# Four weight chunks of the second layer's MLP multiplied unsplit, and the turned tile copied once in fp32

## The chip, the cores and the metric

The kernel runs on the 8 cores of one Trainium2 chip, each core with its own slice of the sequence and no exchange between cores. The metric is the device time of one execution in microseconds, that of the slowest core. TensorE (PE in the profile) multiplies, VectorE (DVE) and ScalarE (ACT) work elementwise, GpSimd (POOL) does little here, and SyncE (SP) issues the DMAs that bring weights from HBM.

## The reference, cut to what matters

Two layers of an encoder trunk are computed in fp32 over 1024 tokens of width 1024: retention in the first layer, sliding-window attention in the second, and behind each the same tail. The change lies in the second layer, in the step from the attention's output to the MLP's first product.

```python
x = layer_norm(alpha * x + h, ln_mix_g[i], ln_mix_b[i])      # h: the mixer's output
x = layer_norm(alpha * x + sq_relu_mlp(x, mlp_w1[i], mlp_w2[i]), ln_ffn_g[i], ln_ffn_b[i])
gate = jax.nn.sigmoid(x @ ple_w_gate[i])
x = x + gate * (p[i] @ ple_w_proj[i])
# sq_relu_mlp: jnp.square(jax.nn.relu(x @ w1)) @ w2, with w1 1024 x 4096 and w2 4096 x 1024
```

## The kernel before

**Chunks.** All weights are laid out as chunks of 128 x 1024 fp32 (512 KB) and brought in one fixed order, `CHUNKS`. SP issues one DMA per chunk (line 552), in that order, into a raw slot. `slot_plan` gives each chunk its slot in advance, and where the slot has been used before, SP first waits until the earlier chunk is given back (`released`, line 484). A chunk has one of two forms.

- A *split* chunk (`WEIGHTS`): ScalarE copies it as fp32r into the weight slot `wh` (the high part, line 1196), VectorE subtracts this from the raw chunk into `wl` (the low part, line 1560), and that gives the raw slot back. TensorE then makes three products per half chunk, high by high, high by low and low by high (`w_form`, lines 739, 742, 743). Six weight slots are left in the second layer.
- A *direct* chunk: TensorE multiplies the raw fp32 as it landed (`w_direct`, line 752). The trace shows two matmul records for each such product. The raw slot is given back by TensorE, with the first product of whatever chunk comes next (`release`).

`direct(chunk)` says which form a chunk has. In the second layer the attention's output weights (`swa_o`) and the gate's (`gate1`) are direct. The MLP's are split: up1, 32 chunks in eight jobs of four, and down1, 32 chunks behind them by turns.

**Queues.** Each engine has one instruction stream, written out by hand, and semaphores connect them. ScalarE and VectorE both call `split(n)` at chosen places. It makes the next parts up to chunk n of `WEIGHTS`, in order, and waits for each chunk's landing. So a split stands in line with the engine's other work. In the second layer's attention ScalarE's stream is

```python
            exps(2)
            split(first_up)
            turned_probs(1)
            heads_out(1)
            exps(3)
            turned_probs(2)
            split(first_up + 1)
```

and goes on with heads_out(2), turned_probs(3), split(first_up + 2), heads_out(3), split(first_up + 4). `first_up` is `NTH["up1", 0]` in both engines' streams. On VectorE, split(first_up) stands between scaled_probs(2) and scaled_probs(3). TensorE's stream there is turn_probs(1) (line 762), heads(1) (line 1044, which needs turned_probs(1)), turn_probs(2), swa_out(1, 0 and 1) (line 752), heads(2), turn_probs(3), swa_out(2, 0), heads(3) and the rest of swa_out.

**From attention to the MLP.** VectorE normalizes the attention's output in four quarters (`token_norm`). TensorE fills the time with unused matmuls (`keep_busy`, line 772) and turns each quarter (`turn_x`, line 762). ScalarE copies a turned quarter out of PSUM as fp32r, the high part of `xt1` (`turned`, line 1484), and VectorE subtracts that from PSUM for the low part (line 2052). Job 0 of up1 starts when the first quarter has both parts; the turns of the third and fourth quarters stand between its products. Job j from 1 on runs half its chunks, then the turn of the hidden tile of job j - 1, then the other half; behind it come four chunks of down1. Ahead of the gate at the end the same norm and turns follow, but ScalarE copies each quarter once, as fp32, into `x3t`, and the gate's chunks are multiplied raw.

Of the kernel before, what the change touches and what calls it, by code (L numbers as in the profile page):

```python
# [22 lines left out]
F32 = mybir.dt.float32  # L23
# [6 lines left out]
P = 128  # L30
# [54 lines left out]

def direct(chunk):

    return chunk[0] in ("w_o", "ple_w0", "gate0", "swa_kv", "swa_o", "gate1") or (chunk[0] == "up0" and chunk[1] < FIRST)


def chunk_plan():
# [209 lines left out]
def build(nc, given, out):  # L301
    ctx = ExitStack()
    with ctx:
# [86 lines left out]
        q_tok = wide("q_tok", 8 * D, [P, D])  # L390
        qw = wide("qw", 9 * D, [P, GROUPS, 2 * OWN])
        xt1 = wide("xt1", 8 * D, [P, KT, 2, OWN], F32R)
        x3t = wide("x3t", 8 * D, [P, KT, OWN])
        prob = wide("prob", 10 * D, [P, PROBS, 4, KEYS])
        hsq = wide("hsq", 10 * D, [P, 2, HALF])
        pt = wide("pt", 8 * D, [P, 2, 4 * KEYS])
# [33 lines left out]
        def sem(name):  # L430
            return ctx.enter_context(nc.semaphore(name))
# [31 lines left out]
        v_turned, q_out, qw_done = sem("v_turned"), sem("q_out"), sem("qw_done")  # L463
        max_done, exp_done, scale_done, pt_done, ot_done = (
            sem(n) for n in ("max_done", "exp_done", "scale_done", "pt_done", "ot_done"))
        acc_set, mv_done, sd_done, x_normed, xt_hi, xt_lo, rescaled = (
            sem(n) for n in ("acc_set", "mv_done", "sd_done", "x_normed", "xt_hi", "xt_lo", "rescaled"))
        hsq_done, ht_hi, ht_lo, gate_done, out_done, pp_done = (
            sem(n) for n in ("hsq_done", "ht_hi", "ht_lo", "gate_done", "out_done", "pp_done"))

# [173 lines left out]
        def _(pe):  # L644
# [87 lines left out]
            def w_form(b, chunks, left, begin=True, end=True, after={}):  # L732

                for c in range(chunks):
                    s = chunk()
                    for a in range(2):
                        xh_, xl_ = left(2 * c + a)
                        w_hi, w_lo = (w[s][:, a * HALF:(a + 1) * HALF] for w in (wh, wl))
                        first = pe.matmul(ps[:, b, :], xh_, w_hi, start=begin and c == a == 0, stop=False)  # L739
                        if a == 0:  # L740
                            first.then_inc(w_used, 1)
                        release(pe.matmul(ps[:, b, :], xh_, w_lo, start=False, stop=False))  # L742
                        mm = pe.matmul(ps[:, b, :], xl_, w_hi, start=False, stop=end and c == chunks - 1 and a == 1)  # L743
                        if 2 * c + a in after:
                            after[2 * c + a]()
                return mm
# [30 lines left out]
            def own(x, k):  # L777
                return x[:, k, 0, x.shape[3] - OWN:], x[:, k, 1, x.shape[3] - OWN:]
# [320 lines left out]
            def turn_x(name, first, c):  # L1099
                pe.wait_ge(x_normed, first + c + 1)  # L1100
                turn((name, c), [acc[:, c * Q + j * P:c * Q + (j + 1) * P] for j in range(Q // P)])

            def xt_ready(k):
                pe.wait_ge(xt_lo, k // (KT // QUARTERS) + 1)
                return own(xt1, k)

            def turned_ahead(name, first):

                for c in range(2):
# [2 lines left out]
            keep_busy(("x2_turn", 0), 11, idt)  # L1112
            turned_ahead("x2_turn", 0)
            b = bank(("up1", 0))
            w_form(b, 4, xt_ready, after={2 * c: lambda c=c: turn_x("x2_turn", 0, 2 + c) for c in range(2)}).then_inc(bank_full[b], 1)
            downs = [bank(("down1", c)) for c in range(2)]

            def turn_hidden(j):
# [3 lines left out]
            for j in range(1, UPS + 1):  # L1122

                if j < UPS:
                    b = bank(("up1", j))
                    w_form(b, 2, lambda k: own(xt1, k), end=False)
                    turn_hidden(j - 1)
                    w_form(b, 2, lambda k: own(xt1, KT // 2 + k), begin=False).then_inc(bank_full[b], 1)
                pe.wait_ge(ht_lo, j)
                for kp, c in [(0, 0), (0, 1), (1, 0), (1, 1)] if j < UPS else [(0, 0), (1, 0), (0, 1), (1, 1)]:  # L1130
                    mm = w_form(downs[c], 1, lambda k: own(h1, 4 * (j - 1) + 2 * kp + k),
                                begin=j == 1 and kp == 0, end=j == UPS and kp == 1)
                    if j == UPS and kp == 1:
                        mm.then_inc(bank_full[downs[c]], 1)
                    if (j, kp, c) == (UPS - 1, 0, 1):
                        turn_hidden(j)
# [1 line left out]
            turned_ahead("x3_turn", QUARTERS)  # L1138
            b = bank(("gate1", 0))
            for c in range(QUARTERS):  # L1140
                pe.wait_ge(xt_hi, QUARTERS + c + 1)
                mm = w_direct(b, lambda a: x3t[:, 2 * c + a, :], c == QUARTERS - 1, c == 0)
                if c < 2:
                    turn_x("x3_turn", QUARTERS, 2 + c)
# [15 lines left out]
        def _(act):  # L1160
# [290 lines left out]
                act.wait_ge(ot_done, g + 1)  # L1451
                act.sem_inc(free(job), 1)

            first_up = NTH["up1", 0]
            split(NTH["swa_q", 7])
            query(0)
            warm(ACT.Exp)
# [21 lines left out]

            def turned(name, parts):  # L1480
                for c in parts:
                    b, t = full(act, (name, c)), Q // P
                    dst = xt1[:, t * c:t * (c + 1), 0, :] if name == "x2_turn" else x3t[:, t * c:t * (c + 1), :]
                    act.activation(dst, ps[:, b, 0:Q].rearrange("p (a s) -> p a s", a=t), ACT.Copy).then_inc(xt_hi, 1)
                    if name == "x3_turn":
                        act.wait_ge(xt_hi, QUARTERS + c + 1)
                        act.sem_inc(free((name, c)), 1)

            split(NTH["up1", 1])
            warm(ACT.Sqrt)  # L1490
            root(0)
            turned("x2_turn", range(2))
            split(NTH["up1", 2])
            turned("x2_turn", range(2, QUARTERS))
            for j in range(UPS + 1):
                if j > 0:
                    if j < UPS:
                        split(NTH["up1", 4 * j + 3])
                    b = full(act, ("h_turn", j - 1))
                    if j - 1 in RAW_PARTS:  # L1500

                        act.wait_ge(raw_lo, SPLITS_UPTO[PART_LAST[j - 1]])
                    act.activation(h1[:, 4 * (j - 1):4 * j, 0, :], ps[:, b, :].rearrange("p (a s) -> p a s", a=4),
                                   ACT.Copy).then_inc(ht_hi, 1)
                if j < UPS:
                    job = ("up1", j)

                    if j == 0:
                        split(NTH["up1", 5])
                    elif j == UPS - 1:  # L1510
                        split(NTH["down1", 4 * j - 2])
                    else:
                        ahead(job)
                    b = full(act, job)
                    if j >= 2:

                        act.wait_ge(hsq_done, j - 1)
                    act.activation(relu1[:, j % 2, :], ps[:, b, :], ACT.Relu).then_inc(relu_done, 1)
                    if j == 0:

                        act.mul(acc[:], acc[:], ALPHA).then_inc(rescaled, 1)
                if j == UPS - 1:

                    split(NTH["down1", 4 * j - 1])
                elif 0 < j < UPS:
                    split(AHEAD[NTH["down1", 4 * j - 1]])
# [10 lines left out]
        def _(dv):  # L1537
# [432 lines left out]
            queries_out(0)  # L1970
            dv.wait_ge(late_in, 16 * LATE)

            first_up = NTH["up1", 0]

            def both(a, g):
                return a[:, :, g].unsqueeze(2).broadcast_to((P, 2, 2))
# [38 lines left out]
            scaled_probs(3)  # L2015
            split(first_up + 4)

            def token_norm(n, jobs, name, following):

# [23 lines left out]
                    dv.scalar_tensor_tensor(out=acc[:, q], in0=acc[:, q], scalar=rstd[:], in1=ln1[:, 2 * n + 1, q],  # L2045
                                            op0=ALU.mult, op1=ALU.add).then_inc(x_normed, 1)

                def lo(c):
                    job, t = (name, c), Q // P
                    b = full(dv, job)  # L2050
                    dv.wait_ge(xt_hi, c + 1)
                    dv.tensor_tensor(xt1[:, t * c:t * (c + 1), 1, :], ps[:, b, 0:Q].rearrange("p (a s) -> p a s", a=t),
                                     xt1[:, t * c:t * (c + 1), 0, :].bitcast(F32), ALU.subtract).then_inc(xt_lo, 1)
                    if c > 0:
                        given_back(c - 1)

                def given_back(c):
                    dv.wait_ge(xt_lo, c + 1)
                    dv.sem_inc(free((name, c)), 1)

                def part(c):
                    centred(c)
                    scaled(c, step[0])
# [4 lines left out]
                dv.wait_ge(sd_done, n + 1)  # L2068
                chain(dv.reciprocal(rstd[:], sd[:]))
                scaled(0, step[0] - 1)  # L2070
                if n > 0:
                    for c in range(1, QUARTERS):
                        part(c)
                    return
                part(1)
                lo(0)
                part(2)
                lo(1)
                split(following[0])
                part(3)  # L2080
                lo(2)
                split(following[1])
                lo(3)
                given_back(QUARTERS - 1)

            split(NTH["up1", 1])
            token_norm(0, [("swa_o", c) for c in range(2)], "x2_turn", [NTH["up1", 1], NTH["up1", 2]])
            for j in range(UPS + 1):
                if j > 0:
                    if j < UPS:  # L2090
# [31 lines left out]
                    split(AHEAD[NTH["down1", 4 * j - 1]])  # L2122
            split(len(WEIGHTS) - 1)
            dv.wait_ge(rescaled, 1)
            token_norm(1, [("down1", c) for c in range(2)], "x3_turn", [])
            for c, h in enumerate(GATES):
                dv.wait_ge(gate_done, c + 1)
                chain(dv.tensor_tensor(gate1[:, h], gate1[:, h], pp1[:, h], ALU.mult))
# [104 lines left out]
```

## Time and profile before

| | us |
|---|---|
| median of 3 runs | 672.6 |
| lowest and highest of them | 671.67, 729.38 |
| the profiled execution | 672.44 |
| its span, slowest core (core 1) | 670.7 |
| spans of the other cores | 666.7 to 668.9 |

The span goes from the first to the last instruction of the core; the time of the execution holds 1.7 us more around it. The rows that follow are of core 1 where nothing else is said. Times in a timeline are counted from the start of the core's span. On the page a "busy" TensorE includes modelled ends of matmuls, so in this document the distance from start to start is used where the price of a matmul is meant.

### The profile page before, as it was taken

How to read it: one execution, taken by the hardware profiler on the slowest of the kernel's cores; microseconds unless marked ns; L12 is line 12 of the kernel's file. 1: busy time of each engine (PE TensorE's matmuls, PEld its weight loads, DVE VectorE, ACT ScalarE, POOL GpSimd, SP SyncE). 2: the span in 40 equal slices, each digit the busy share in tenths (PEclk: the TensorE clock that was granted, in tenths of full speed). 3: DMA queues.
4: the chain of work that ended last, by engine and by line, in shares of the span. 5: the costliest groups of instructions: out<-in, count | busy, mean ns of one | idle time of the engine just before them, and what ended most of it. 6: DMA issues, size and time to landing. Idle time of an engine off the chain costs nothing.

```text
span 670.7 us, 10186 instructions; the slowest of 8 cores (666.7 to 670.7 us)
## 1 busy us (share of the span) xinstructions
PE 658.5 (98%) x3860; PEld 599.9 (89%) x3860; DVE 448.5 (67%) x687; ACT 326.2 (49%) x525; POOL 60.7 (9%) x76
## 2 busy tenths in 40 slices
PE   7999999999999999999999999999999999999998
PEld 6788888999999999999999999999999657888874
DVE  3564443588737786655678888666477767989882
ACT  4422221176625554304367665555255567777642
POOL 0065463400001000000200000000000000000000
PEclk9899999999999999999999999999999999999999
DMA  8924337177632755668984576877567987899980
GB/s 247 312 91 149 104 116 140 51 224 229 226 123 64 252 184 133 214 219 253 296 297 160 190 229 228 237 230 236 169 228 223 325 313 252 282 315 338 330 301 32
DMA packets 40641, 143.21 MB, mean 214 GB/s; under 512 B 4816, under 2 KB 5888, under 8 KB 40592
## 3 DMA queue, kind: packets, MB, share of 16 engines
q1 hardware_dynamic: 38304, 135.55, 62.8%
q0 software_dynamic: 2288, 7.00, 4.2%
q8 instruction: 31, 0.51, 0.3%
q14 instruction: 18, 0.15, 0.1%
HBM read 141.22 MB, written 1.31 MB: 213 GB/s over the span
## 4 chain that ended last, share of the span: by engine, by line
PE 91%; DVE 4%; DMA 2%; issue 1%; ACT 1%; POOL 1%; SPq 0%; DVEq 0%; ACTq 0%
PE ps L722 22%; PE ps L697 12%; PE ps L726 10%; PE ps L739 5%; PE ps L743 5%; PE ps L742 5%; PE ps L824 4%; PE ps L829 4%; PE ps L828 4%; PE ps L871 3%; PE ps L875 3%; PE ps L874 3%; PE ps L752 3%; DMA raw<-in_x_feat 2%; PE ps L855 2%
## 5 line engine op out<-in xcount | busy, mean ns | idle before, releaser
L1560 DVE TENSOR_TENSOR wl<-raw,wh 128x1024 fp32r<-128x1024 f32 x112 | 138.5, 1250 | 32.7 <-ACT wh L1196 31.9
L1196 ACT ACTIVATE wh<-raw 128x1024 fp32r<-128x1024 f32 x112 | 117.0, 1055 | 87.2 <-PE ps L722 70.5
L722 PE MATMUL ps<-xw,wh 128*128 128x384 f32 x376 | 108.0, 360 | 1.4 <-DVE wl L1560 1.4
L726 PE MATMUL ps<-xw,wl 128*128 128x192 f32 x376 | 94.2, 250 | 0.0
L722 PEld LDWEIGHTS ps<-xw,wh 128*128 128x128 f32 x376 | 70.5, 188 | 1.7 <-issue 1.6
L726 PEld LDWEIGHTS ps<-xw,wl 128*128 128x128 f32 x376 | 71.8, 191 | 0.2
L722 PE MATMUL ps<-h,wh 128*128 128x384 f32 x216 | 62.4, 361 | 0.0
L726 PE MATMUL ps<-h,wl 128*128 128x192 f32 x216 | 54.5, 252 | 0.0
L824 PE MATMUL ps<-xs,wh 128*128 128x512 f32 x126 | 51.0, 404 | 3.1 <-DVE xs L1560 2.7
L829 PE MATMUL ps<-xs,wl 128*128 128x512 f32 x126 | 50.2, 399 | 0.0
L828 PE MATMUL ps<-xs,wh 128*128 128x512 f32 x126 | 50.2, 398 | 0.0
L726 PEld LDWEIGHTS ps<-h,wl 128*128 128x128 f32 x216 | 41.3, 191 | 0.0
L722 PEld LDWEIGHTS ps<-h,wh 128*128 128x128 f32 x216 | 40.5, 188 | 0.0
L824 PEld LDWEIGHTS ps<-xs,wh 128*128 128x128 f32 x126 | 24.1, 191 | 9.8 <-DVE xs L1560 3.1
L829 PEld LDWEIGHTS ps<-xs,wl 128*128 128x128 f32 x126 | 24.0, 190 | 5.7
L828 PEld LDWEIGHTS ps<-xs,wh 128*128 128x128 f32 x126 | 24.2, 192 | 5.5
L1210 ACT ACTIVATE lo_half<-ps 128x192 f32<-128x192 f32 x40 | 13.0, 327 | 23.5 <-PE ps L726 23.5
L871 PE MATMUL ps<-dec,wh 128*128 128x384 f32 x72 | 24.1, 335 | 0.0
L875 PE MATMUL ps<-dec,wl 128*128 128x384 f32 x72 | 23.8, 331 | 0.0
L874 PE MATMUL ps<-dec,wh 128*128 128x384 f32 x72 | 23.8, 330 | 0.0
L739 PE MATMUL ps<-wh,xt 128*128 128x512 f32 x54 | 22.1, 409 | 0.9 <-DVE wl L1560 0.6
L739 PE MATMUL ps<-wh,h 128*128 128x512 f32 x54 | 21.5, 398 | 0.4 <-DVE wl L1560 0.2
(348 smaller groups left out, 1494.4 us busy)
## 6 DMA issues: line engine op xcount, KB each, us to landing
raw<-in_down SPq DMA_DIRECT2D x41, 512.0 KB, 4.8
raw<-in_up SPq DMA_DIRECT2D x35, 512.0 KB, 6.5
raw<-in_w_g SPq DMA_DIRECT2D x16, 512.0 KB, 4.6
raw<-in_x_tok SPq DMA_DIRECT2D x16, 512.0 KB, 4.9
raw<-in_w_v SPq DMA_DIRECT2D x16, 512.0 KB, 4.5
raw_window<-in_up SPq DMA_DIRECT2D x9, 512.0 KB, 6.2
raw_window<-in_down SPq DMA_DIRECT2D x9, 512.0 KB, 8.6
raw<-in_w_q SPq DMA_DIRECT2D x8, 512.0 KB, 6.4
```

The lines of the kernel that those rows point to most:

```text
L697: mm = pe.matmul(ps[:, b, 0:columns], w[:, k % KT * P:(k % KT + 1) * P], right(k), start=k == 0, stop=end)
L722: first = pe.matmul(ps[:, b, 0:2 * WIN], wh[s][:, w], x, start=k == 0, stop=False)
L726: mm = pe.matmul(ps[:, b, WIN:2 * WIN], wl[s][:, w], x[:, 0], start=False, stop=k == chunks * KT - 1)
L739: first = pe.matmul(ps[:, b, :], xh_, w_hi, start=begin and c == a == 0, stop=False)
L824: first = pe.matmul(ps[:, b, :], wh[s][:, w], xs[:, 0, k, cut], start=k == 0, stop=False)
L828: pe.matmul(ps[:, b, :], wh[s][:, w], xs[:, 1, k, cut], start=False, stop=False)
L829: mm = pe.matmul(ps[:, b, :], wl[s][:, w], xs[:, 0, k, cut], start=False, stop=k == KT - 1)
L871: first = pe.matmul(to, wh[s][:, w], hi, start=j == 0, stop=False)
L874: pe.matmul(to, wh[s][:, w], lo, start=False, stop=False)
L875: mm = pe.matmul(to, wl[s][:, w], hi, start=False, stop=j == JT - 1)
L1196: act.activation(wh[slot][:], raw[r][:], ACT.Copy).then_inc(raw_hi, 1)
L1560: dv.tensor_tensor(lo, src, hi.bitcast(F32), ALU.subtract).then_inc(raw_lo, 1)
```

## The change

Chunks 0 to 3 of up1, the whole of job 0, become direct chunks. Both engines' `first_up` becomes `NTH["up1", 4]`, so that the same five calls of `split` in the attention now make chunks 4 to 7 of up1 and chunk 0 of down1; one more, down1's chunk 1, is made behind the norm. ScalarE copies each turned quarter once, as fp32, into a new tile `x2t` and gives the bank back itself. Job 0 multiplies this tile with the raw chunks. For jobs 1 to 7, ScalarE then makes the high part of `xt1` with one copy of all of `x2t`, and VectorE the low part with one subtraction; job 1 waits for that. The raw slots of the four chunks are now given back by TensorE. The turned tile ahead of the gate is handled as before, under a new semaphore.

```diff
 def direct(chunk):
-    return chunk[0] in ("w_o", "ple_w0", "gate0", "swa_kv", "swa_o", "gate1") or (chunk[0] == "up0" and chunk[1] < FIRST)
+    return chunk[0] in ("w_o", "ple_w0", "gate0", "swa_kv", "swa_o", "gate1") or (chunk[0] == "up0" and chunk[1] < FIRST) or (
+        chunk[0] == "up1" and chunk[1] < 4)
...
-        x3t = wide("x3t", 8 * D, [P, KT, OWN])
+        x2t, x3t = wide("x2t", 13 * D, [P, KT, OWN]), wide("x3t", 8 * D, [P, KT, OWN])
...
             b = bank(("up1", 0))
-            w_form(b, 4, xt_ready, after={2 * c: lambda c=c: turn_x("x2_turn", 0, 2 + c) for c in range(2)}).then_inc(bank_full[b], 1)
+            for c in range(QUARTERS):
+                pe.wait_ge(xt_out, c + 1)
+                mm = w_direct(b, lambda a: x2t[:, 2 * c + a, :], c == QUARTERS - 1, c == 0)
+                if c < 2:
+                    turn_x("x2_turn", 0, 2 + c)
+            mm.then_inc(bank_full[b], 1)
...
                 if j < UPS:
                     b = bank(("up1", j))
+                    pe.wait_ge(xt_lo, 1)
                     w_form(b, 2, lambda k: own(xt1, k), end=False)
...
-            first_up = NTH["up1", 0]
+            first_up = NTH["up1", 4]
...
-            split(NTH["up1", 1])
             warm(ACT.Sqrt)
             root(0)
-            turned("x2_turn", range(2))
-            split(NTH["up1", 2])
-            turned("x2_turn", range(2, QUARTERS))
+            turned("x2_turn", range(QUARTERS))
+            act.activation(xt1[:, :, 0, :], x2t[:], ACT.Copy).then_inc(xt_hi, 1)
+            split(NTH["down1", 1])
...
-            first_up = NTH["up1", 0]
+            first_up = NTH["up1", 4]
...
-                part(1)
-                lo(0)
-                part(2)
-                lo(1)
-                split(following[0])
-                part(3)
-                lo(2)
-                split(following[1])
-                lo(3)
-                given_back(QUARTERS - 1)
-
-            split(NTH["up1", 1])
-            token_norm(0, [("swa_o", c) for c in range(2)], "x2_turn", [NTH["up1", 1], NTH["up1", 2]])
+                for c in range(1, QUARTERS):
+                    part(c)
+
+            token_norm(0, [("swa_o", c) for c in range(2)])
+            dv.wait_ge(xt_hi, 1)
+            dv.tensor_tensor(xt1[:, :, 1, :], x2t[:], xt1[:, :, 0, :].bitcast(F32), ALU.subtract).then_inc(xt_lo, 1)
+            split(NTH["down1", 1])
```

## Rows read from the trace of the kernel before

**Rows 1.** Part 1 of the page: busy time, share of the span, instructions.

```profile
PE 658.5 (98%) x3860; PEld 599.9 (89%) x3860; DVE 448.5 (67%) x687; ACT 326.2 (49%) x525; POOL 60.7 (9%) x76
```

**Rows 2.** Part 4 of the page: the chain that ended last, by engine.

```profile
PE 91%; DVE 4%; DMA 2%; issue 1%; ACT 1%; POOL 1%; SPq 0%; DVEq 0%; ACTq 0%
```

**Rows 3.** Timeline of ScalarE in attention: start, length in us; idle in brackets.

```profile
534.45 0.19 ACT L1435 ACTIVATE per_row<-per_row 128x4 f32<-128x4 f32 x1
534.54 1.04 ACT L1196 ACTIVATE wh<-raw 128x1024 fp32r<-128x1024 f32 x1
535.49 0.57 ACT L1443 ACTIVATE pt<-ps 128x512 f32<-128x512 f32 x1
```

**Rows 4.** Timeline of TensorE in the same stretch.

```profile
534.58 0.60 PE L762 MATMUL ps<-idt,prob 128*128 128x128 f32 x4
536.16 0.69 PE L1044 MATMUL ps<-pt,vn 128*64 128x64 f32 x16 [0.99 <-issue]
537.11 0.66 PE L762 MATMUL ps<-idt,prob 128*128 128x128 f32 x4 [0.27 <-DVE prob L2004]
537.60 3.60 PE L752 MATMUL ps<-raw_far,ot 128*128 128x512 f32 x8
```

**Rows 5.** Line 552, the DMA issue of ("up1", 4) alone, with its landing.

```profile
L552 SPq DMA_DIRECT2D raw_part<-in_up x1: 1433/1433/1433, 520.2 to 520.2; - x1
...
DMA to landing us min/median/max: 19.6/19.6/19.6
```

**Rows 6.** Busy time by stretch: PE, PEld, DVE, ACT, POOL, granted clock, DMA share, GB/s.

```profile
526.00:546.00 20.00, 18.45 (x136) 11.33 (x136) 12.93 (x32) 13.46 (x43) 0.00 (x0) 1.00 1.00 357
```

**Rows 7.** Timeline of core 4's ScalarE, the same copy as in rows 3.

```profile
531.02 1.04 ACT L1196 ACTIVATE wh<-raw 128x1024 fp32r<-128x1024 f32 x1
```

**Rows 8.** Core 4's DMA issue of ("up1", 4), with its landing.

```profile
L552 SPq DMA_DIRECT2D raw_part<-in_up x1: 736/736/736, 515.7 to 515.7; - x1
...
DMA to landing us min/median/max: 18.2/18.2/18.2
```

**Rows 9.** Timeline of TensorE from the turns to job 1 of up1.

```profile
553.32 0.44 PE L762 MATMUL ps<-idt,acc 128*128 128x128 f32 x2 [0.39 <-DVE acc L2045]
554.01 0.47 PE L739 MATMUL ps<-wh,xt 128*128 128x512 f32 x1 [0.26 <-DVE xt L2052]
...
560.23 0.39 PE L739 MATMUL ps<-wh,xt 128*128 128x512 f32 x1
...
563.01 0.60 PE L762 MATMUL ps<-idt,hsq 128*128 128x128 f32 x4
564.23 0.50 PE L739 MATMUL ps<-wh,xt 128*128 128x512 f32 x1 [0.62 <-DVE wl L1560]
```

**Rows 10.** Timeline of TensorE in the gate stage.

```profile
652.99 0.44 PE L762 MATMUL ps<-idt,acc 128*128 128x128 f32 x2 [0.34 <-DVE acc L2045]
653.26 1.88 PE L752 MATMUL ps<-raw_far,x3t 128*128 128x512 f32 x4
...
657.14 3.60 PE L752 MATMUL ps<-raw,x3t 128*128 128x512 f32 x8
660.58 1.45 PE L1152 MATMUL ps<-raw,x3t 128*128 128x384 f32 x4
```

**Rows 11.** Timeline of TensorE early in the span.

```profile
17.27 0.80 PE L824 MATMUL ps<-xs,wh 128*128 128x512 f32 x1 [2.66 <-DVE xs L1560]
...
20.41 0.39 PE L828 MATMUL ps<-xs,wh 128*128 128x512 f32 x1
```

**Rows 12.** The two stretches around it; the granted clock is the third number from the end.

```profile
15.00:18.00 3.00, 0.72 (x2) 0.64 (x3) 2.00 (x2) 2.64 (x3) 0.00 (x0) 0.83 1.00 328
18.00:21.00 3.00, 3.00 (x10) 2.36 (x9) 2.84 (x3) 1.50 (x2) 0.00 (x0) 0.60 1.05 294
```

**Rows 13.** Part 5 of the page: the two halves of a split.

```profile
L1560 DVE TENSOR_TENSOR wl<-raw,wh 128x1024 fp32r<-128x1024 f32 x112 | 138.5, 1250 | 32.7 <-ACT wh L1196 31.9
L1196 ACT ACTIVATE wh<-raw 128x1024 fp32r<-128x1024 f32 x112 | 117.0, 1055 | 87.2 <-PE ps L722 70.5
```

More of the change, by code:

```diff
@@ L465, in build @@
             sem(n) for n in ("max_done", "exp_done", "scale_done", "pt_done", "ot_done"))
-        acc_set, mv_done, sd_done, x_normed, xt_hi, xt_lo, rescaled = (
-            sem(n) for n in ("acc_set", "mv_done", "sd_done", "x_normed", "xt_hi", "xt_lo", "rescaled"))
+        acc_set, mv_done, sd_done, x_normed, xt_out, xt_hi, xt_lo, rescaled = (
+            sem(n) for n in ("acc_set", "mv_done", "sd_done", "x_normed", "xt_out", "xt_hi", "xt_lo", "rescaled"))
         hsq_done, ht_hi, ht_lo, gate_done, out_done, pp_done = (
@@ L1101, in turn_x @@
                 turn((name, c), [acc[:, c * Q + j * P:c * Q + (j + 1) * P] for j in range(Q // P)])
-            def xt_ready(k):
-                pe.wait_ge(xt_lo, k // (KT // QUARTERS) + 1)
-                return own(xt1, k)
             def turned_ahead(name, first):
@@ L1140, in _ @@
             for c in range(QUARTERS):
-                pe.wait_ge(xt_hi, QUARTERS + c + 1)
+                pe.wait_ge(xt_out, QUARTERS + c + 1)
                 mm = w_direct(b, lambda a: x3t[:, 2 * c + a, :], c == QUARTERS - 1, c == 0)
@@ L1481, in turned @@
                 for c in parts:
[L1482 to L1487, printed above, removed]
-            split(NTH["up1", 1])
+                    n, t = QUARTERS * (name == "x3_turn") + c, Q // P
+                    dst = (x2t if name == "x2_turn" else x3t)[:, t * c:t * (c + 1), :]
+                    act.activation(dst, ps[:, full(act, (name, c)), 0:Q].rearrange("p (a s) -> p a s", a=t),
+                                   ACT.Copy).then_inc(xt_out, 1)
+                    act.wait_ge(xt_out, n + 1)
+                    act.sem_inc(free((name, c)), 1)
             warm(ACT.Sqrt)
             root(0)
-            turned("x2_turn", range(2))
-            split(NTH["up1", 2])
-            turned("x2_turn", range(2, QUARTERS))
+            turned("x2_turn", range(QUARTERS))
+            act.activation(xt1[:, :, 0, :], x2t[:], ACT.Copy).then_inc(xt_hi, 1)
+            split(NTH["down1", 1])
             for j in range(UPS + 1):
@@ L1500, in _ @@
                     if j - 1 in RAW_PARTS:
-                        act.wait_ge(raw_lo, SPLITS_UPTO[PART_LAST[j - 1]])
+                        released(act, PART_LAST[j - 1])
                     act.activation(h1[:, 4 * (j - 1):4 * j, 0, :], ps[:, b, :].rearrange("p (a s) -> p a s", a=4),
@@ L2016, in _, with token_norm @@
             split(first_up + 4)
-            def token_norm(n, jobs, name, following):
+            def token_norm(n, jobs):
                 for c, job in enumerate(jobs):
@@ L2046, in scaled @@
                                             op0=ALU.mult, op1=ALU.add).then_inc(x_normed, 1)
[L2048 to L2059, printed above, removed]
                 def part(c):
@@ L2070, in token_norm @@
                 scaled(0, step[0] - 1)
[L2071 to L2074, printed above, removed]
-                part(1)
-                lo(0)
-                part(2)
-                lo(1)
-                split(following[0])
-                part(3)
-                lo(2)
-                split(following[1])
-                lo(3)
-                given_back(QUARTERS - 1)
-            split(NTH["up1", 1])
-            token_norm(0, [("swa_o", c) for c in range(2)], "x2_turn", [NTH["up1", 1], NTH["up1", 2]])
+                for c in range(1, QUARTERS):
[4 more added lines that the diff above has]
+            split(NTH["down1", 1])
             for j in range(UPS + 1):
@@ L2124, in _ @@
             dv.wait_ge(rescaled, 1)
-            token_norm(1, [("down1", c) for c in range(2)], "x3_turn", [])
+            token_norm(1, [("down1", c) for c in range(2)])
             for c, h in enumerate(GATES):
```

## The prediction

> **What bounds the kernel now.** I read the page first. TensorE is busy for 98% of the span [rows 1], and the chain that ended last runs on it for 91% [rows 2]. So an edit is worth what it does to TensorE's in-order queue: work added there, or a wait put ahead of work there, goes to the end, while time saved on VectorE or ScalarE counts only where TensorE waits for it. Next I read the timelines of ScalarE and TensorE around the second layer's attention, because the diff moves a line there that is easily overlooked: `first_up`, the first weight chunk that ScalarE splits while attention runs, becomes ("up1", 4) instead of ("up1", 0). Then come the landing times of those chunks, the start of the MLP, and for the price of a raw chunk the gate stage at the end, which already multiplies raw chunks by a turned fp32 tile in just the loop that up1 gets. The profiled execution took 672.44 us against a median of 672.6 us, so its sum can be set beside the median as it is.
>
> **The change, part by part.**
>
> *ScalarE's queue in attention.* After exps(2), `split(first_up)` copies one chunk and only then come turned_probs(1), heads_out(1) and exps(3). Today the chunk is ("up1", 0). Its copy starts at 534.54 us with no idle time ahead of it, straight behind the last small activation at 534.45, and turned_probs(1) follows at 535.49 [rows 3]. In the changed kernel the loop passes over the four direct chunks and waits for ("up1", 4). All five chunks stand in the same SP queue in the same order, with the same releases up to there, so ("up1", 4) should land when it does now: issued at 520.2 and landed 19.6 us later [rows 5], at 539.8 us. It cannot come much earlier, as the DMA engines' mean share is 1.00 at 357 GB/s from 526 to 546 us [rows 6]. So ScalarE, and behind it turned_probs(1), waits 539.8 - 534.54 = 5.26 us. TensorE needs that tile for heads(1): it starts at 536.16, already after 0.99 us of idle time, and everything behind it is in order [rows 4]. One small credit: turn_probs(2) waited 0.27 us for VectorE [rows 4], whose scaled_probs(2) stands ahead of its own split and is done by then. Cost: +5.26 - 0.27 = +4.99 us. The waits differ by core: on core 4 the copy starts at 531.02 [rows 7] and the chunk lands 18.2 us after 515.7 [rows 8], a wait of 2.9 us. I take core 1's, since the slowest core sets the time, and keep 2.9 as the low end. VectorE waits in the same split; behind it is scaled_probs(3), which needs exps(3) anyway, so this adds nothing.
>
> *TensorE's clock.* The idle time ahead of heads(1) grows from 0.99 to about 6.2 us. This execution shows what an idle stretch can do: on core 1, after 2.66 us without matmuls, the one at 17.27 us takes 0.80 us, and the granted clock is 0.83 in 15 to 18 us and 0.60 in 18 to 21 [rows 11, 12], so part of the time at the lower level of 1.2 GHz. The seven matmuls from 17.27 to 20.41 take 3.14 us; at full clock two split chunks, 12 such matmuls, take 563.01 - 560.23 = 2.78 us [rows 9], 0.232 us each, so seven would take 1.62. The loss was 1.5 us. I expect the clock to fall here and take +1.5, with bounds of 0 and twice that. The products behind heads(1) keep TensorE continuously busy (3.60 us of swa_out [rows 4]), so the loss is on the path. The Trainium skill, TensorE: Matmul & The Clock Gate, section What's actually happening, says that "the default state is throttled, and activity releases the throttle"; the trace's fall after idling agrees, and this speaks against the change.
>
> *The first up job, raw.* Today up1's job 0 runs from 554.01 to the first matmul of job 1 at 560.23, 6.22 us with two turns inside [rows 9]. The gate stage's first job is the changed form exactly: four raw chunks and two turns, from 653.26 to 660.58, 7.32 us [rows 10]. So +1.10 us. High end: swa_out's raw chunks take 3.60 us for two [rows 4], which gives +1.4. The Trainium skill, FP8 and Floating Point Precision, section TensorE Precision Notes, counts four passes through the array for true fp32; set against the three products of the split, 8 further passes of 0.232 us would cost 1.86 instead of 1.10. The gate stage's rows say less than that, so the row decides.
>
> *The start of the first up job.* Today its first matmul comes 554.01 - 553.32 = 0.69 us after the turn of the second quarter begins, because it waits for VectorE's low part of the first quarter (0.26 idle) [rows 9]. In the gate stage, which waits for ScalarE's copy only, the same distance is 0.27 us [rows 10]. So -0.42 us.
>
> *The low part for jobs 1 to 7.* One copy and one subtraction over all eight tiles now stand ahead of job 1. After the last turn the gate stage has two raw chunks, 660.58 - 657.14 = 3.44 us [rows 10]. In that time ScalarE does a quarter's copy (at most the 0.57 of a copy twice as wide [rows 3]) and a 128x1024 copy (1.06), and VectorE a 128x1024 subtraction (1.25) [rows 13]: 2.9 us. Cover is left, some 0.5 us; without it the cost would be a few tenths. I take 0.
>
> *A wait that goes.* The second half of up1's job 1 waited 0.62 us for VectorE's split of ("up1", 6) [rows 9], late since its weight slot was freed only by job 0. In the changed kernel chunks 4 to 7 and two down chunks already fill the six slots. So -0.62 us. Next late would be ("down1", 2), needed two chunks after job 1 ends; its split has a whole half job of cover.
>
> *What costs nothing.* Four splits leave ScalarE (1.06 each) and VectorE (1.25 each) [rows 13], as do four quarter subtractions; TensorE waited for none but those counted. The raw slots of chunks 0 to 3 are given back by TensorE's use instead of VectorE's split. In SP's in-order queue the next four chunks, ("up1", 11) and ("down1", 4) to 6, then go out one per 7.32 / 4 = 1.83 us instead of the 1.47 that 512 KB take at 357 GB/s: 1.4 us lost. Their first use lies behind job 1, the first four down chunks and job 2's first three, 11 chunks of 1.39 us, which hides it.
>
> Sum: 4.99 + 1.5 + 1.10 - 0.42 - 0.62 = +6.55 us. From 672.44 this is 679.0 us, slower by 1.0%; with the whole of 2% (13.5 us) being about what a measurement of this kernel can tell from no change, it counts as the same.
>
> **Rivals.**
> - *The chunk is there in time* (not slower). If ("up1", 4) has landed when exps(2) ends, the wait and the clock loss vanish and 1.10 - 0.42 - 0.62 = +0.1 remains: 672.5 us. It decides at a landing 5.26 us earlier on core 1, 2.9 on core 4. For it: landings differ by core. Against: saturated DMA engines and an unchanged issue order [rows 6].
> - *The wait without the clock.* ScalarE waits, but the clock holds: 679.0 - 1.5 = 677.5 us; with core 4's shorter wait, 675.1. For: idle gaps of about a microsecond leave the clock at 1.00 here [rows 4, 6]. Against: 6.2 us is over twice the gap after which it fell.
> - *A second wait behind the first.* Delayed swa_out delays the release of its raw slots, and so the issue of ("down1", 0), which ScalarE splits ahead of the norm's square root. If it came late by as much again with another fall of the clock, 679.0 + 5.2 + 1.5 = 685.7 us, and beyond with the next chunk. Against: that split moves back with the attention too, so the distance stays.
>
> **How the numbers follow.** The forecast as summed 0.55; the wait without the clock 0.22; no wait 0.09; a second wait 0.12; anything else 0.02. For the range I take the short wait without clock loss at the bottom (675.1, a little under for variation in landings) and at the top the clock loss doubled, the dear raw chunk and some of a second wait (680.5 + 0.3 + 2): 674.5 to 683.0. Faster by over 2% has no mechanism: 0.01. Slower by over 2% needs the second wait at full price or more: 0.07. Within 2%: 0.92.
>
> **What would show it.** In the changed profile, ScalarE idle some 3 to 5 us ahead of its first split of an up chunk in attention, released by a DMA; TensorE idle 4 to 6 us ahead of heads(1), then a granted clock below 1.00 for some us; job 0 of up1 as 32 records of raw matmuls over about 7.3 us; no idle time in the middle of job 1. No idle time ahead of heads(1) would make the forecast wrong towards 672.5; idle time of several us after the turns of the normed tile would be the second wait.

## The result, and the profile after

The changed kernel takes 681.18 us (median of all 7 runs; 679.13 is the lowest) against 673.83 us for the kernel before: ratio 1.0108, 95% interval 1.0089 to 1.0127. Ratios here and below leave out runs in which one die's clock was held down, which happens to either kernel. The profiled execution took 679.74 us, its span is 677.9 us on core 2, the slowest; the kernel before had 672.44 and 670.7 on core 1. The two cores reach turn_probs(1) at nearly the same time, 534.62 and 534.58 us, so the timelines can be laid side by side from there.

First ScalarE, which answers to [rows 3]:

```profile
534.49 0.19 ACT L1438 ACTIVATE per_row<-per_row 128x4 f32<-128x4 f32 x1
539.46 1.06 ACT L1199 ACTIVATE wh<-raw_part 128x1024 fp32r<-128x1024 f32 x1 [4.78 <-DMA raw_part<-in_up]
540.42 0.58 ACT L1446 ACTIVATE pt<-ps 128x512 f32<-128x512 f32 x1
```

The split that stood straight behind the last activation now waits 4.78 us, and the bracket names a DMA of an up chunk as what ended the wait. turned_probs(1) starts at 540.42. TensorE, answering to [rows 4]:

```profile
534.62 0.60 PE L763 MATMUL ps<-idt,prob 128*128 128x128 f32 x4
541.10 1.13 PE L1045 MATMUL ps<-pt,vn 128*64 128x64 f32 x16 [5.88 <-issue]
542.16 1.12 PE L763 MATMUL ps<-idt,prob 128*128 128x128 f32 x4
543.07 5.26 PE L753 MATMUL ps<-raw_far,ot 128*128 128x512 f32 x8
548.26 0.69 PE L1045 MATMUL ps<-pt,vn 128*64 128x64 f32 x16
```

heads(1) follows 5.88 us of idle time instead of 0.99. Each of the next three steps then takes longer than its twin: 1.13 us instead of 0.69 for the same sixteen matmuls, 1.12 instead of 0.66 for the turn, 5.26 instead of 3.60 for the same two chunks. The fourth takes 0.69 us again. The stretches show why; columns as in [rows 6], the granted clock third from the end:

```profile
530.00:535.00 5.00, 5.00 (x28) 2.90 (x28) 3.95 (x12) 3.87 (x19) 0.00 (x0) 1.00 0.96 337
535.00:541.00 6.00, 0.22 (x3) 0.00 (x0) 2.41 (x7) 1.54 (x2) 0.00 (x0) 0.88 0.98 377
541.00:544.00 3.00, 2.90 (x22) 2.30 (x23) 0.77 (x1) 1.56 (x9) 0.00 (x0) 0.50 0.34 138
544.00:547.00 3.00, 3.00 (x6) 1.25 (x5) 1.73 (x4) 2.10 (x6) 0.00 (x0) 0.60 0.34 75
547.00:550.00 3.00, 3.00 (x26) 1.56 (x25) 0.54 (x1) 0.82 (x2) 0.00 (x0) 1.00 0.75 251
```

The clock falls late in the idle stretch, is at its lower level all through 541 to 544 and most of 544 to 547, and is back from 547 on. The last columns show the DMA engines running dry meanwhile (a share of 0.34), since swa_out gives its raw slots back later: SP issues the next chunk, down1's first, at 545.01 us, where the kernel before issued it at 538.66.

Then the start of the MLP, answering to [rows 9]:

```profile
560.44 0.44 PE L763 MATMUL ps<-idt,acc 128*128 128x128 f32 x2 [0.40 <-DVE acc L2047]
560.72 1.88 PE L753 MATMUL ps<-raw,x2t 128*128 128x512 f32 x4
...
564.59 3.60 PE L753 MATMUL ps<-raw_part,x2t 128*128 128x512 f32 x8
...
567.86 0.56 PE L740 MATMUL ps<-wh,xt 128*128 128x512 f32 x1
568.26 0.39 PE L743 MATMUL ps<-wl,xt 128*128 128x512 f32 x1
...
571.50 0.66 PE L763 MATMUL ps<-idt,hsq 128*128 128x128 f32 x4 [0.55 <-DVE hsq L2093]
571.91 0.48 PE L740 MATMUL ps<-wh,xt 128*128 128x512 f32 x1
...
583.13 0.60 PE L763 MATMUL ps<-idt,hsq 128*128 128x128 f32 x4
```

The last row's twin in the kernel before, the second turn of a hidden tile, is this one; with it the rest of the span, from turn_probs(1) on, can be cut into stretches:

```profile
575.85 0.60 PE L762 MATMUL ps<-idt,hsq 128*128 128x128 f32 x4
```

| from start to start, us | before, core 1 | after, core 2 | difference |
|---|---|---|---|
| turn_probs(1) to heads(1) | 1.58 | 6.48 | +4.90 |
| heads(1) to the turn of the second normed quarter | 17.16 | 19.34 | +2.18 |
| that turn to job 0's first product | 0.69 | 0.28 | -0.41 |
| job 0 | 6.22 | 7.14 | +0.92 |
| job 1's first half, to the first hidden turn | 2.78 | 3.64 | +0.86 |
| to the second hidden turn | 12.84 | 11.63 | -1.21 |
| from there to the end of the span | 94.8 | 94.8 | 0 |

The sum is +7.2 us, which is the difference of the spans. The first two rows, ScalarE's wait and what follows it, hold 7.1 of it; the whole MLP part of the change, raw products included, holds 0.2.

The table sets one core against one core, and the first two rows differ by core. In the kernel before they are 1.57 to 1.59 and 17.15 to 17.17 us on all eight cores. In the changed kernel's execution heads(1) came 2.6 to 6.1 us later than that, and the stretch behind it took 1.0 to 2.4 us longer, together 4.1 to 8.5 us by core. The stretches of the MLP up to the second hidden turn agree within 0.02 us on all of them.

### The profile page after: what moved, and what is told of

It is laid out like the page before. It is cut to its first block, busy times and chain, and to the rows that moved or that the text cites. A ratio compares the mean times of both kernels' runs of the same rounds, so it can differ in the third digit from the quotient of the medians.

```text
span 677.9 us, 10152 instructions; the slowest of 8 cores (671.5 to 677.9 us)
## 1 busy us (share of the span) xinstructions
PE 662.2 (98%) x3852; PEld 600.9 (89%) x3852; DVE 443.8 (65%) x680; ACT 324.4 (48%) x522; POOL 60.7 (9%) x76
## 4 chain that ended last, share of the span: by engine, by line
PE 85%; DMA 5%; DVE 3%; issue 3%; ACT 2%; POOL 1%; SPq 1%; DVEq 0%; ACTq 0%
PE ps L723 22%; PE ps L727 10%; PE ps L698 7%; PE ps L753 4%; PE ps L740 4%; PE ps L744 4%; PE ps L743 4%; PE ps L825 4%; PE ps L830 4%; PE ps L829 4%; PE ps L872 3%; PE ps L876 3%; PE ps L875 3%; DMA raw<-in_up 2%; PE ps L856 2%
## 5 line engine op out<-in xcount | busy, mean ns | idle before, releaser
L1562 DVE TENSOR_TENSOR wl<-raw,wh 128x1024 fp32r<-128x1024 f32 x108 | 133.8, 1250 | 32.3 <-ACT wh L1199 31.6
L1199 ACT ACTIVATE wh<-raw 128x1024 fp32r<-128x1024 f32 x108 | 113.3, 1055 | 86.3 <-PE ps L723 68.8
L825 PE MATMUL ps<-xs,wh 128*128 128x512 f32 x126 | 50.1, 398 | 1.2 <-DVE xs L1562 1.0
L829 PE MATMUL ps<-xs,wh 128*128 128x512 f32 x126 | 49.7, 394 | 0.0
L1562 DVE TENSOR_TENSOR wl<-raw_window,wh 128x1024 fp32r<-128x1024 f32 x16 | 19.1, 1223 | 7.7 <-ACT wh L1199 7.4
L698 PE MATMUL ps<-xg,raw 128*128 128x194 f32 x112 | 20.8, 330 | 0.7 <-DMA raw<-in_up 0.7
```

The costliest lines, as they stand in the source:

```text
L698: mm = pe.matmul(ps[:, b, 0:columns], w[:, k % KT * P:(k % KT + 1) * P], right(k), start=k == 0, stop=end)
L825: first = pe.matmul(ps[:, b, :], wh[s][:, w], xs[:, 0, k, cut], start=k == 0, stop=False)
L829: pe.matmul(ps[:, b, :], wh[s][:, w], xs[:, 1, k, cut], start=False, stop=False)
L1199: act.activation(wh[slot][:], raw[r][:], ACT.Copy).then_inc(raw_hi, 1)
L1562: dv.tensor_tensor(lo, src, hi.bitcast(F32), ALU.subtract).then_inc(raw_lo, 1)
```

## The experiments

The theory: the loss is ScalarE's wait for the landing of ("up1", 4) ahead of turned_probs(1), plus the fall of TensorE's clock that the idle time brings. The main rival: the raw products, their longer hold on raw slots and the single copy cost the time. A smaller one: the clock's fall hides under ScalarE's chain and costs nothing.

**Undo the wait, keep the rest.** ScalarE's first split of an up chunk moves behind turned_probs(2), and VectorE's behind scaled_probs(3). The last call now ends at chunk 7 of up1, so down1's chunk 0 is made behind the norm, together with its chunk 1.

```diff
             exps(2)
-            split(first_up)
             turned_probs(1)
             heads_out(1)
             exps(3)
             turned_probs(2)
-            split(first_up + 1)
+            split(first_up)
             heads_out(2)
             turned_probs(3)
-            split(first_up + 2)
+            split(first_up + 1)
             heads_out(3)
-            split(first_up + 4)
+            split(first_up + 3)
...
             scaled_probs(2)
-            split(first_up)
             scaled_probs(3)
-            split(first_up + 4)
+            split(first_up + 3)
```

> The changed kernel with ScalarE's and VectorE's first split of an up chunk moved behind the attention's chain: ScalarE splits (up1, 4) after turned_probs(2), then one chunk at each of the next places, VectorE all of them after scaled_probs(3); all raw products and the single copy stay. Theory (the loss is ScalarE's wait for the landing plus the clock it costs): the idle time ahead of heads(1) goes back to about 1 us, the clock stays at 1.00 in attention, and the time comes back to that of the kernel before within 1 us, ratio 0.999 to 1.002. Rival (the raw products, their later return of raw slots and the single copy cost the time): still slower by 6 to 8 us, ratio about 1.010.

Measured: ratio 0.9998, interval 0.9980 to 1.0015. The whole loss is gone with every raw product in place. On the slowest core, 7, ScalarE still waits for the landing, but where little hangs on it (first fence, ScalarE): the stretch behind heads(1) takes 17.78 us there against 17.40 to 17.42 on the other cores; heads(1) follows 0.73 us of idle time (second fence, TensorE):

```profile
538.25 0.57 ACT L1446 ACTIVATE pt<-ps 128x512 f32<-128x512 f32 x1
540.70 1.06 ACT L1199 ACTIVATE wh<-raw_part 128x1024 fp32r<-128x1024 f32 x1 [1.88 <-DMA raw_part<-in_up]
541.66 0.36 ACT L1452 ACTIVATE ot<-ps 128x256 f32<-128x256 f32 x1
```

```profile
535.32 0.69 PE L1045 MATMUL ps<-pt,vn 128*64 128x64 f32 x16 [0.73 <-issue]
```

**The wait alone.** The kernel before, all chunks split, with one wait added.

```diff
             exps(2)
+            late = CHUNKS.index(("up1", 4))
+            act.wait_ge(raw_in[RAW_PLACE[late][0]], 16 * (RAW_NTH[late] + 1))
             split(first_up)
```

> The kernel before, with one added wait: ScalarE waits for the landing of (up1, 4) ahead of split(first_up), which still splits (up1, 0). Nothing is raw that was split. Theory: idle time of 4 to 6 us ahead of heads(1), the granted clock at its lower level behind it, and about 7 us more than before, ratio 1.009 to 1.012. Rival (the loss belongs to the raw part): the wait is made up for later, within 2 us of before, ratio below 1.003.

Measured: ratio 1.0112, interval 1.0082 to 1.0142, the changed kernel's loss without any of its raw products. TensorE's rows on the slowest core, 6, have the same two marks, the idle time and the stretched matmuls behind it, and the stretch from 545 to 548 us runs at the lower level:

```profile
542.16 1.12 PE L1044 MATMUL ps<-pt,vn 128*64 128x64 f32 x16 [8.04 <-issue]
```

```profile
545.00:548.00 3.00, 3.00 (x5) 1.32 (x4) 1.68 (x4) 2.16 (x7) 0.00 (x0) 0.50 0.15 22
```

These two runs tell the theory from the main rival: the loss goes with every raw product in place, and comes back without any.

**The clock by itself.** Unused products fill TensorE's idle time in the changed kernel; the wait stays.

```diff
             turn_probs(1)
+            keep_busy(("heads", 1), 20, idt)
             heads(1)
```

> The changed kernel with 20 unused 128x128 products on TensorE between turn_probs(1) and heads(1), some 4.4 us of work put into the idle time; the wait for the landing stays. Theory (the wait costs 4.9 us and the fall of the clock behind it 2.2 to 2.5): the clock stays at 1.00 in attention and the time is 2 to 2.5 us below the changed kernel, ratio to before about 1.007 to 1.008. Rival (products behind heads(1) wait for ScalarE anyway, so the lower clock hides under it): no gain, ratio about 1.011, or more where the products outlast the wait.

Measured: ratio 1.0104, interval 1.0072 to 1.0136, which by the time settles nothing: the interval holds the 1.007 to 1.008 that I expected as well as the rival's 1.011. The cores of its one profiled execution say more, because 20 products filled the wait on some and not on others. Where 0.85 us or less was left idle (cores 1, 2 and 5) the clock stayed, and the stretch from heads(1) to the second normed turn took 16.97 to 16.99 us. On cores 0, 3, 4 and 7, with 1.97 to 2.65 us left, it fell, and the stretch took 18.40 to 18.51. Core 6 kept its clock after 1.98 us and took 16.98. Core 3, then core 6:

```profile
541.64 1.12 PE L1045 MATMUL ps<-pt,vn 128*64 128x64 f32 x16 [2.04 <-issue]
```

```profile
542.18 0.69 PE L1045 MATMUL ps<-pt,vn 128*64 128x64 f32 x16 [1.98 <-issue]
```

**More of it,** with 28 products in place of 20, to hold the clock on every core.

```diff
-            keep_busy(("heads", 1), 20, idt)
+            keep_busy(("heads", 1), 28, idt)
```

> The changed kernel with 28 unused products ahead of heads(1) instead of the 20 of the run before, some 6.2 us of work, so that less than 1 us of idle time is left on any core with a wait like those seen. Theory (the fall of the clock is a cost of its own, 1.0 to 2.6 us by core): the clock stays at 1.00 in attention on nearly all cores, heads(1) to the second turn takes 17.0 us on each, and the time is 1.5 to 2.5 us below the changed kernel, ratio to before 1.007 to 1.009, with the rest of the loss left. Rival (the wait alone sets the time): ratio about 1.011 as before.

Measured: ratio 1.0062, interval 1.0038 to 1.0087, by its middle a little below the 1.007 to 1.009 that I expected. The granted clock is 1.000 on all eight cores, and the stretch behind heads(1) takes 16.97 to 16.99 us on each. The slowest core, 7:

```profile
533.55 6.42 PE L773 MATMUL ps<-idt 128*128 128x128 f32 x56
540.58 0.69 PE L1045 MATMUL ps<-pt,vn 128*64 128x64 f32 x16 [0.62 <-issue]
```

So the lower clock was a cost of its own: in the changed kernel's execution the same stretch takes 18.18 to 19.59 us by core, 1.2 to 2.6 us more than 16.98. By the ratios it is 0.0046 of 673.83, 3.1 us, with intervals that leave some 2 us either way. The wait itself stays (heads(1) came 7.47 us behind turn_probs(1) on core 7), and the products cannot take that away.

**Another order of the transfers.** The changed kernel, with the chunks that ScalarE wants first brought first.

```diff
+    plan += [("up1", c) for c in (4, 5, 6, 7, 0, 1, 2, 3)]
-    for j in range(UPS + 1):
-        if j < UPS:
+    for j in range(1, UPS + 1):
+        if 1 < j < UPS:
             plan += [("up1", 4 * j + c) for c in range(4)]
```

> The changed kernel with another order of the transfers: chunks 4 to 7 of up1 are brought ahead of chunks 0 to 3, which keep their raw form; the engines' streams stay. (up1, 4) then lands where (up1, 0) did, about 1 to 2 us before ScalarE asks for it. Theory (what counts is the landing against the place in ScalarE's queue): no wait, no fall of the clock, the time of the kernel before within 1 us, ratio 0.999 to 1.002. Rival (direct chunks in the queue cost time by holding their slots): still slower by 5 us or more, since the four raw chunks now land later and hold their slots just as long.

Measured: 671.97 and 676.15 us, the only two runs that a ratio could use, which is too few for an interval. The mechanism shows in the profile: no core has more than 1.09 us of idle time ahead of heads(1), and ScalarE's first split of an up chunk has no idle time before it on any core, as here on core 0:

```profile
531.89 1.04 ACT L1200 ACTIVATE wh<-raw 128x1024 fp32r<-128x1024 f32 x1
```

The slowest core, 1, had been delayed long before: its clock fell at 328 us, in the first layer.

**The moved splits, with one more repair.** The 0.55 us ahead of the first hidden turn was new. ScalarE's rows in the changed kernel show where it comes from:

```profile
565.29 1.06 ACT L1495 ACTIVATE xt<-x2t 128x1024 fp32r<-128x1024 f32 x1
568.52 1.06 ACT L1199 ACTIVATE wh_spin<-raw_far 128x1024 fp32r<-128x1024 f32 x1 [2.17 <-PE ps L740]
569.48 0.58 ACT L1520 ACTIVATE relu<-ps 128x512 f32<-128x512 f32 x1
```

`split(NTH["down1", 1])` stands ahead of job 0's relu and waits 2.17 us for a matmul of job 1 (L740). A weight slot counts as free when the next split chunk has begun. The slot of ("down1", 1) held attention's last query chunk, and the next split chunk after that is now ("up1", 4), job 1's first. So the relu, the square and the turn wait for job 1 to begin. The repair, put on top of the first experiment's moved splits, makes ("down1", 0) where both were made, and ("down1", 1) behind job 0's relu, on both engines.

```diff
-            split(NTH["down1", 1])
+            split(NTH["down1", 0])
...
+                elif j == 0:
+                    split(NTH["down1", 1])
                 elif 0 < j < UPS:
                     split(AHEAD[NTH["down1", 4 * j - 1]])
```

> The first experiment's order (ScalarE splits (up1, 4) after turned_probs(2)), and in addition the split of (down1, 1) moved on both engines behind the first job's relu, since there it waited for the start of job 1 and kept the relu back. Theory: the idle time of 0.55 us ahead of the first turn of the hidden tile goes, the stretch from the second turn of the normed tile to that turn falls from 11.05 to 10.5 us, and the time is about 0.4 us below the kernel before, ratio 0.998 to 1.001: too little to be told from no change by the time, but seen in the stretch. Rival (the relu or the square is late for another reason): the stretch stays at 11.05 us.

Measured: ratio 0.9983, interval 0.9967 to 1.0000. From the second normed turn to the first hidden turn it is 10.34 to 10.38 us on all cores, where the first experiment had 11.05 or 11.06; the two TensorE rows are of the slowest core, 2:

```profile
553.72 0.44 PE L763 MATMUL ps<-idt,acc 128*128 128x128 f32 x2 [0.39 <-DVE acc L2047]
...
564.09 0.60 PE L763 MATMUL ps<-idt,hsq 128*128 128x128 f32 x4
```

The same with the other order of the transfers instead of the moved splits:

> The other repair: chunks 4 to 7 of up1 brought ahead of chunks 0 to 3, ScalarE's places in attention as in the changed kernel, and the split of (down1, 1) moved behind the first job's relu. Theory (only the landing against the place in the queue counts): heads(1) waits about 1 us as in the kernel before, the clock stays, ratio 0.997 to 1.001. Rival (the raw chunks landing later, or held longer, starve later splits): TensorE waits of some us in the MLP, ratio above 1.003.

Measured: ratio 0.9982, interval 0.9968 to 0.9996, with a median of 672.01 us. That is 0.2% below the kernel before, and no different from the ratio of 0.9983 with the moved splits. In the profiled execution TensorE's stretch from the second normed turn to the second hidden turn is 10.37 + 11.57 = 21.9 us, against 22.5 before. No core waits over 1.45 us ahead of heads(1).

## Why the prediction was right

It forecast 679.0 us from 672.44, +6.55; the profiled execution took 679.74, +7.30, and the ratio of 1.0108 is 7.3 us too. Step by step, with the slowest cores' stretches:

- *ScalarE's queue in attention*, forecast 4.99: the copy of ("up1", 4) began at 539.46 us where I forecast the landing for 539.8, heads(1) came 4.90 later, and without the loss of the clock the stretch behind it gave 17.16 - 16.97 = 0.19 back, so 4.7 us. Right in place and size, but the size with luck: I priced it from one core of another execution, and over the cores of the changed kernel's execution the same delay was 2.6 to 6.1 us. The second run above shows that this wait makes the loss in a kernel without a raw up chunk.
- *The clock*, forecast 1.5 with bounds 0 and 3: 19.34 - 16.97 = 2.37 us. This term was mis-sized. I took the loss of [rows 11], where the clock was back 3.14 us after work began again; here it was low from before heads(1) at 541.10 until about 546.4 (0.60 over the 3 us from 544 is 0.6 us at the upper level, if it rose once), over 5 us of work. That it is a cost of its own is shown by the 28 products.
- *The first up job, raw*, forecast 1.10: job 0 took 0.92 more, and from the first product of job 1 to its second it is 0.40 us instead of 0.23, so 1.09 together. Right, by the stretches; no experiment took this term alone. My high end used the 3.60 of [rows 4], which holds a modelled end; from start to start the two chunks take 541.13 - 537.60 = 3.53 us. A raw half chunk takes 1.72 / 2 = 0.86 us by [rows 10], in two records, where three products of the split take 0.70. The Trainium skill (FP8 and Floating Point Precision, section TensorE Precision Notes) counts four passes through the array for true fp32. By that count a pass would be 0.215 us, an estimate, against 0.232 for a product of the split, so the rows and the count differ less than I put it; no run shows the passes one by one.
- *The start*, forecast -0.42: -0.41.
- *A wait that goes*, forecast -0.62: this failed in one half. The wait went: from the first hidden turn to the next product it is 0.41 us instead of 1.22. Another 0.32 us went that the page of the profile had not marked as idle, together 1.13 of the 1.21 in the table. In the kernel before, the first product of down1 behind job 1 begins 0.55 us after the last of job 1, where 0.23 is the rule, and the modelled end of that one covers most of the gap.

```profile
566.88 0.40 PE L743 MATMUL ps<-wh,xt 128*128 128x512 f32 x1
567.43 0.47 PE L739 MATMUL ps<-wh,h 128*128 128x512 f32 x1
```

  But my sentence that chunks 4 to 7 and two down chunks "already fill the six slots" was wrong: the sixth slot is free only when job 1 begins, and the split that waits for it holds up the relu. That cost 0.69 us (11.05 - 10.36), and I had no term for it. The idle time of 0.55 us that it left in the middle of job 1 is one of the signs that I said would not be there. Only the experiment with the repair shows that this was its cause.
- *What costs nothing*: the low part for jobs 1 to 7 and the later return of the four raw slots cost nothing that the rows show. From the second hidden turn to the end both kernels take 94.8 us.

The whole MLP part came to +0.2 where I had forecast +0.06, which is luck: the 0.69 us that I missed and the 0.59 that the vanished wait gave beyond my 0.62 nearly cancel. The attention part came to 7.1 where I had 6.5. One sign was miscounted: job 0 shows 4 + 4 + 8 = 16 records, not 32, since four chunks hold eight products of two records each. Of the rivals, no wait at all came true only in the kernels that were made for it. A wait with the clock unharmed is what the 28 products show. A second wait behind the first didn't come: ("down1", 0) was issued 6.4 us later than before, but its split moved back with the attention, as the argument against it said, and had no idle time ahead of it:

```profile
553.59 1.04 ACT L1199 ACTIVATE wh<-raw_queries 128x1024 fp32r<-128x1024 f32 x1
```

## What to carry to other kernels

When a change takes items out of a queue that two engines walk in step, look at what the remaining calls now name. Here the same five calls asked for chunks that land four transfers later, in front of work on the path, and the landing time against the place in the stream gave the price of the wait, to within the spread of the cores. A wait of some microseconds on TensorE's path costs more than its length where the clock falls with it, so fill it or move it. The form of multiplication, which the change was about, cost 0.2 us with all that hung on it, and with the late weight slot repaired it gained 0.6 us in TensorE's stretch (21.9 against 22.5).

## What the runs showed of the hardware

- TensorE's clock did not go by the length of the last idle gap alone: with the 20 products, gaps of 1.97 and 2.04 us were followed by a fall, one of 1.98 us was not. It can also fall after work has begun again: on core 3 of the changed kernel heads(1) ran at full speed after 3.58 us of idle time, and only the products behind it were slow.

```profile
535.38 0.69 PE L1045 MATMUL ps<-pt,vn 128*64 128x64 f32 x16 [3.58 <-issue]
...
536.54 5.37 PE L753 MATMUL ps<-raw_far,ot 128*128 128x512 f32 x8
```

- Once low, it stayed low for different times behind the start of work: over 5 us on core 2 of the changed kernel, but about 3 us on core 0, where heads(1) began at 540.07. The clock's cost in the stretch ran from 1.2 to 2.6 us by core, in one execution of one program. Core 0:

```profile
540.00:543.00 3.00, 2.93 (x22) 2.32 (x23) 0.74 (x1) 1.59 (x8) 0.00 (x0) 0.50 0.40 164
543.00:546.00 3.00, 3.00 (x8) 1.10 (x6) 1.75 (x4) 2.08 (x6) 0.00 (x0) 1.00 0.44 145
```

- The wait for one chunk differs by some 4 us between the cores of one execution. In the changed kernel's execution the idle time ahead of heads(1) was 3.58 us on core 3 and 7.06 on core 5; with the wait alone it was 3.89 to 8.04. The core that waits longest need not be the slowest: core 5 ended at 677.0 us, core 2 at 677.9.
